# Moving the weight row's transpose and swapping two stages of the attention pipeline

## Chip, cores and metric

The kernel runs on one core of a Trainium2 chip. The metric is the device time of one execution in microseconds (us). In the rows, PE is TensorE's matmuls, PEld its weight loads, DVE VectorE, ACT ScalarE, POOL GpSimd, SP SyncE.

## What is computed

The reference is one inference step of a hybrid decoder layer: an input projection, two attention mixers for a prompt of 1024 tokens and for 32 sample tokens, an output projection and a convolutional feed-forward. The change touches the attention of the prompt alone. Per head it is

```python
logits = einsum(q, k) * ATT_SCALE + bias            # masked by causal distance / window
m = max(logits); p = exp(logits - m); s = sum(p)
out = (p @ v) / s                                    # for two of three kinds also times a sigmoid gate
```

Mixer A has 8 heads (one softmax over keys counted by how many of its three dilated windows hold them). Mixer B's 8 heads have a branch over all earlier keys and one over a window of 512, each multiplied by a gate, and summed into the rows of the compressed branch.

## The kernel before

`prompt_attention` is one stage of the program; the sample's attention is done ahead of it and `ffn` follows. Its work is cut in 12 items: 3 kinds (mixer A; mixer B over all keys; mixer B over the window) by 4 pairs of heads. An item has 8 units, one for each tile of 128 queries (`qt`), so there are `U` = 96 units. A unit reads `nk` tiles of 128 keys: 1, 2, ... 8 in the 8 items of the first two kinds, 1, 2, 3, 4, 5, 5, 5, 5 in the 4 items of the window kind. In what follows "step n" is the step of the pipeline in which a unit with n key tiles gets its scores.

A unit `u` goes through this:

- `scores` (TensorE): per chunk of up to 512 keys and per head of the pair one matmul with 64 rows of the array into `psS`, which holds two chunks. Chunk c waits for the logits of chunk c-2.
- `logits` (VectorE): adds the bias table into `L` (three units deep) and takes the maximum. `nm` is its negative.
- exp (ScalarE, line 794): in place in `L`, one instruction for each head, with the sum into `sm`.
- `reciprocals` (VectorE) and the weight row (GpSimd, lines 752 and 757): `rgB` holds 1/sum, times the gate, repeated over the 64 columns of each head.
- `transposes` (TensorE, line 693): the 2 nk blocks of 128x128 of `L`, and after them the block `rgB`, into `psT`, four blocks to a bank, three banks in a ring. So a unit takes ceil((2 nk + 1) / 4) banks. A bank waits until the bank three before it has been copied.
- copies to `PT` (three units deep): banks with number % 3 == 2 by VectorE (line 840), the others by ScalarE (line 788).
- `values` (TensorE, line 713): V with 64 columns of the array for each head, `PT` moving, summed in `psO`. It begins with waits for all copies of the unit and for `s_wt` of the unit before.
- `finish` (VectorE, line 852): `psO` times the transposed weight row, which it reads in the last block of `PT`, into `mixT`, or into `tmp`, which GpSimd adds to `mixT` (line 768).

Each engine has its own program, and runs it in order. All go through steps s = 0 to 98, and the order inside a step is written out by hand. Before the change:

- TensorE: `scores(s)`, `values(s-3)`, `transposes(s-2)`
- ScalarE: copies of unit s-2, exp of unit s
- VectorE: `logits(s)`, `copies(s-2)`, `reciprocals(s-1)`, `finish(s-3)`
- GpSimd: weight row of unit s, addition of unit s-4

Of the kernel before, what the change touches and what calls it, by code (L numbers as in the profile page):

```python
# [8 lines left out]
ALU = mybir.AluOpType  # L9
ACT = mybir.ActivationFunctionType  # L10
AXX = mybir.AxisListType.X

P = 128
# [521 lines left out]
def prompt_attention(nc, io, scr, mixT, wo, cv, s_mix, s_wo, s_cvl):  # L535
# [18 lines left out]
    for u in range(U):  # L554
        nk = parts(u)[5]
        chunk0.append(chunk0[-1] + -(-nk // 4))
        bank0.append(bank0[-1] + -(-(2 * nk + 1) // 4))

    def on_dve(bank):
        return bank % 3 == 2  # L560
# [5 lines left out]
    with ExitStack() as stack:  # L566
# [8 lines left out]
        V = m.sb("V", [P, 2, QT, P])  # L575
        T = m.sb("T", [P, 2, 2, SEQ])
        L = m.sb("L", [P, 3, 2, SEQ])
        PT = m.sb("PT", [P, 3, 2 * SEQ + P])
        mx = m.sb("mx", [P, U, 2, 2])
        mm2 = m.sb("mm2", [P, U, 2])  # L580
        nm = m.sb("nm", [P, U, 2])
# [1 line left out]
        rg = m.sb("rg", [P, U, 2])  # L583
        rgB = m.sb("rgB", [P, 4, 2, HD])
        tmp = m.sb("tmp", [P, 4, P])
        psS = m.ps("psS", [P, 2, 2, 512])
        psT = m.ps("psT", [P, 3, 512])
        psO = m.ps("psO", [P, 2, 2 * P])
# [15 lines left out]
        s_rg = m.sem("weight_ready")  # L604
        s_rr = m.sem("reciprocal_ready")
        s_pv = m.sem("pv_in_psum")
        s_wt = m.sem("weighted")
        s_o = m.sem("unit_added")
        block = m.block()
# [48 lines left out]
        @block.tensor  # L658
        def _(pe):
            def scores(u):  # L660
                it, ki, p, qt, j0, nk = parts(u)
                i = it % 2
                for c in range(chunk0[u], chunk0[u + 1]):
                    k0 = (c - chunk0[u]) * 512
                    w = min(512, nk * P - k0)
                    if c >= 2:
                        pe.wait_ge(s_lg, 2 * (c - 1))
                    for h in range(2):
                        r = slice(h * HD, h * HD + HD)
                        pe.matmul(psS[:, c % 2, h, 0:w], qT[r, i, qt * P:qt * P + P],  # L670
                                  kT[r, i, j0 * P + k0:j0 * P + k0 + w], start=True, stop=True).then_inc(s_qk, 1)

            def transposes(u):
                nk = parts(u)[5]
                if u == 0:
                    pe.wait_ge(s_id, 16)
                pe.wait_ge(s_ex, 2 * (u + 1))
                for b in range(bank0[u], bank0[u + 1]):
                    if b >= 3:
                        na, nd = copied(b - 2)  # L680
                        if on_dve(b - 3):
                            pe.wait_ge(s_cd, nd)
                        else:
                            pe.wait_ge(s_ca, na)
                    x0 = 4 * (b - bank0[u])
                    for x in range(x0, min(x0 + 4, 2 * nk + 1)):
                        j, h = x // 2, x % 2
                        if x < 2 * nk:
                            turned = L[:, u % 3, h, j * P:j * P + P]
                        else:  # L690
                            pe.wait_ge(s_rg, u + 1)
                            turned = rgB[:, u % 4, :, :].rearrange("p h d -> p (h d)")
                        mm = pe.transpose(psT[:, b % 3, (x - x0) * P:(x - x0) * P + P], turned, ident[:, :])  # L693
                    mm.then_inc(s_tr, 1)

            def values(u):
                it, ki, p, qt, j0, nk = parts(u)
                i = it % 2
                na, nd = copied(bank0[u + 1])
                pe.wait_ge(s_ca, na)  # L700
                if nd:
                    pe.wait_ge(s_cd, nd)
                if u:
                    pe.wait_ge(s_wt, u)
                if u == QT:
                    pe.wait_ge(s_gl, 32)
                    pe.matmul(psO[:, u % 2, 0:QT * 24], flip[:, :],
                              gates[:, :, :].rearrange("p t n -> p (t n)"), start=True, stop=True).then_inc(s_gf, 1)
                    pe.wait_ge(s_gs, 1)
                for j in range(nk):  # L710
                    for h in range(2):
                        v0 = h * HD if ki == 0 else 0
                        mm = pe.matmul(psO[h * HD:h * HD + HD, u % 2, 0:P], V[:, i, j0 + j, v0:v0 + HD],  # L713
                                       PT[:, u % 3, (2 * j + h) * P:(2 * j + h) * P + P],
                                       start=(j == 0), stop=(j == nk - 1))
                        if j == nk - 1:
                            mm.then_inc(s_pv, 1)

            for s in range(U + 3):
                if s < U:  # L720
                    if s % QT == 0:
                        it = s // QT
                        pe.wait_ge(s_ld[it % 2], 96 * (it // 2 + 1))
                        pe.wait_ge(s_qr, it + 1)
                    scores(s)
                if s >= 3:
                    values(s - 3)
                if 2 <= s < U + 2:
                    transposes(s - 2)

        @block.gpsimd
        def _(pool):
            def reverse(it):
                pool.wait_ge(s_ld[it % 2], 96 * (it // 2 + 1))
                if it >= 2:
                    pool.wait_ge(s_qk, 2 * chunk0[QT * (it - 1)])
                pool.tensor_copy(qT[:, it % 2, :].rearrange("p (t n) -> p t n", n=P),  # L737
                                 backwards(qL[:, it % 2, :], QT)).then_inc(s_qr, 1)

            reverse(0)  # L740
            for s in range(U + 4):
                if s % QT == QT - 2 and s // QT + 1 < NIT:
                    reverse(s // QT + 1)
                if s < U:
                    u = s
                    it, ki, p, qt, j0, nk = parts(u)
                    pool.wait_ge(s_rr, u + 1)
                    if u >= 4:
                        pool.wait_ge(s_tr, bank0[u - 3])
                    w = rg[:, u, :].unsqueeze(2).to_broadcast([P, 2, HD])  # L750
                    if ki == 0:
                        pool.tensor_copy(rgB[:, u % 4, :, :], w).then_inc(s_rg, 1)
                    else:
                        g0 = 6 * p + kinds[ki]["gate"]
                        if u == 4 * QT:
                            pool.wait_ge(s_gs, 1)
                        pool.tensor_tensor(rgB[:, u % 4, :, :], w,
                                           gsig[:, qt, g0:g0 + 4:3].unsqueeze(2).to_broadcast([P, 2, HD]),
                                           ALU.mult).then_inc(s_rg, 1)
                if s >= 4:  # L760
                    u = s - 4
                    it, ki, p, qt, j0, nk = parts(u)
                    if ki:
                        o = mixT[:, 4 + p, qt * P:qt * P + P]
                        pool.wait_ge(s_wt, u + 1)
                        if u == 4 * QT:
                            pool.wait_ge(s_mc, 16)
                        pool.tensor_tensor(o, o, tmp[:, u % 4, :], ALU.add).then_inc(s_o, 1)

        @block.scalar  # L770
        def _(act):
            for s in range(U + 3):
# [4 lines left out]
                if 2 <= s < U + 2:  # L777
                    u = s - 2
                    nk = parts(u)[5]
                    if u >= 3:  # L780
                        act.wait_ge(s_wt, u - 2)
                    for b in range(bank0[u], bank0[u + 1]):
                        if on_dve(b):
                            continue
                        x0 = 4 * (b - bank0[u]) * P
                        w = min(512, (2 * nk + 1) * P - x0)
                        act.wait_ge(s_tr, b + 1)
                        nc.scalar.activation(PT[:, u % 3, x0:x0 + w], psT[:, b % 3, 0:w], ACT.Copy).then_inc(s_ca, 1)  # L788
                if s < U:
                    w = parts(s)[5] * P  # L790
                    act.wait_ge(s_nm, s + 1)
                    for h in range(2):
                        x = L[:, s % 3, h, 0:w]
                        nc.scalar.activation(x, x, ACT.Exp, bias=nm[:, s, h:h + 1], scale=1.0,  # L794
                                             accum_out=sm[:, s, h:h + 1]).then_inc(s_ex, 1)

        @block.vector
        def _(dve):
# [31 lines left out]
            def copies(u):  # L830
                nk = parts(u)[5]
                for b in range(bank0[u], bank0[u + 1]):
                    if not on_dve(b):
                        continue
                    x0 = 4 * (b - bank0[u]) * P
                    w = min(512, (2 * nk + 1) * P - x0)
                    if u >= 3:
                        dve.wait_ge(s_wt, u - 2)
                    dve.wait_ge(s_tr, b + 1)
                    dve.tensor_copy(PT[:, u % 3, x0:x0 + w], psT[:, b % 3, 0:w]).then_inc(s_cd, 1)  # L840

            def finish(u):
                it, ki, p, qt, j0, nk = parts(u)
                dve.wait_ge(s_pv, 2 * (u + 1))
                w = PT[:, u % 3, 2 * nk * P:(2 * nk + 1) * P]
                if ki == 0:
                    o = backwards(mixT[:, p, qt * P:qt * P + P])
                else:
                    o = backwards(tmp[:, u % 4, :])
                    if u >= 4 * QT + 4:  # L850
                        dve.wait_ge(s_o, u - 3 - 4 * QT)
                dve.tensor_tensor(o, psO[:, u % 2, 0:P], w, ALU.mult).then_inc(s_wt, 1)  # L852

            for s in range(U + 3):
                if s < U:
# [2306 lines left out]
```

## Time and profile before

| | |
|---|---|
| median of 3 runs | 2439.15 us (2438.34 to 2441.35) |
| the profiled execution | 2439.15 us, its span from first to last instruction 2437.3 us |
| prompt_attention, first to last of its work | 1069.7 to 1421.3 us, 351.6 us |
| its engines' busy time | PE 336, PEld 236, DVE 236, ACT 237, POOL 72 us |
| TensorE's granted clock, whole span | 0.958 of full speed |

The span is shown by the profile in us from the first instruction. A busy span of PE holds the modelled end of each matmul, so 96% busy is not 96% of its peak.

### The profile page before, as it was taken

What the parts mean: (1) busy time and instruction counts of PE and PEld (TensorE: products, weight loads), DVE (VectorE), ACT (ScalarE), POOL (GpSimd) and SP (SyncE); (2) the same over time, 40 slices, a digit from 0 to 9 for tenths busy, and PEclk for the clock granted to TensorE, in tenths of its full rate; (3) what the DMA queues carried; (4) which work ended last, traced back from release to release, by engine and by line L of the source; (5) the groups of instructions that cost most, each with busy time, mean ns of one, the idle gap of its engine ahead of it and who ended that gap; (6) DMA issues with size and microseconds to landing.
All of it is one profiled execution on the core that took longest, in us unless ns stands there. A gap on an engine that the chain in (4) does not pass through costs nothing. (4 is left out here: it accounts for less than half of the span.)

```text
span 2437.3 us, 34859 instructions
## 1 busy us (share of the span) xinstructions
PE 2249.2 (92%) x13904; PEld 1468.8 (60%) x13904; DVE 979.5 (40%) x2346; ACT 567.7 (23%) x1186; POOL 463.9 (19%) x664
## 2 busy tenths in 40 slices
PE   7999998999769587869999989999999999999998
PEld 3445666666446355646666644588888888744443
DVE  3101002333223254446666732476777666400210
ACT  3000001333122133336666621110111101000100
POOL 1313311222000235301122210122232232000000
PEclk8999997999878799979999999999999999999999
DMA  6822114777286768742224232275665623600110
GB/s 226 241 75 78 48 39 155 295 279 279 88 278 244 288 249 333 307 161 87 79 79 135 76 95 69 95 236 196 207 225 190 225 87 88 225 0 1 63 38 17
DMA packets 162358, 376.32 MB, mean 154 GB/s; under 512 B 44230, under 2 KB 100910, under 8 KB 144271
## 3 DMA queue, kind: packets, MB, share of 16 engines
q1 hardware_dynamic: 128284, 148.68, 19.4%
q0 software_dynamic: 25216, 149.43, 15.9%
q10 hardware_dynamic: 8698, 75.99, 9.0%
q8 instruction: 111, 1.82, 0.3%
q14 instruction: 49, 0.40, 0.1%
HBM read 345.71 MB, written 99.65 MB: 183 GB/s over the span
## 5 line engine op out<-in xcount | busy, mean ns | idle before, releaser
L2667 PE MATMUL ff_ps<-ff_hx,ff_aw 128*128 128x264 f32 x2464 | 550.1, 386 | 0.9 <-DVE ff_hx L2906 0.9
L2667 PEld LDWEIGHTS ff_ps<-ff_hx,ff_aw 128*128 128x128 f32 x2464 | 467.3, 190 | 80.8 <-issue 1.2
L369 PE MATMUL in_ps<-in_w,in_xT 128*128 128x512 f32 (+1 forms) x512 | 199.6, 545 | 0.0
L814 DVE CUSTOM_DVE_ANT_0 pa_L<-pa_psS,pa_T 128x512 f32<-128x512 f32 (+3 forms) x288 | 138.9, 532 | 57.9 <-PE pa_psS L670 56.9
L369 PEld LDWEIGHTS in_ps<-in_w,in_xT 128*128 128x128 f32 x512 | 95.2, 190 | 93.6 <-issue 84.9
L794 ACT ACTIVATE pa_L<-pa_L,pa_nm 128x640 f32<-128x640 f32 (+3 forms) x192 | 141.6, 743 | 24.9 <-DVE pa_nm L824 23.9
L491 DVE TENSOR_SCALAR in_yout<-in_ps 128x512 f32<-128x512 f32 (+2 forms) x44 | 26.1, 592 | 300.3 <-PE in_ps L369 190.9
L670 PE MATMUL pa_psS<-pa_kT,pa_qT 64*128 64x512 f32 (+3 forms) x576 | 116.3, 510 | 18.4 <-POOL pa_qT L737 18.4
L1057 DVE COPY cmp_KT<-cmp_psT 128x512 f32<-128x512 f32 x128 | 88.5, 691 | 96.5 <-PE cmp_psT L973 95.0
L713 PE MATMUL pa_psO<-pa_PT,pa_V 128*64 128x128 f32 x1632 | 110.8, 279 | 11.9 <-DVE pa_tmp L852 4.3
L713 PEld LDWEIGHTS pa_psO<-pa_PT,pa_V 128*64 128x64 f32 x1632 | 88.6, 137 | 50.2 <-ACT pa_PT L788 28.8
L788 ACT ACTIVATE pa_PT<-pa_psT 128x512 f32<-128x512 f32 (+2 forms) x182 | 92.2, 543 | 108.1 <-PE pa_psT L693 106.4
L383 PE MATMUL in_ps<-in_xT,in_w 128*128 128x352 f32 x384 | 113.9, 459 | 0.0
L983 PE MATMUL cmp_psH<-cmp_KT,pre_w 64*64 64x512 f32 x1024 | 113.3, 592 | 0.0
L693 PE MATMUL pa_psT<-pa_ident,pa_L 128*128 128x128 f32 x816 | 112.6, 282 | 0.2 <-ACT pa_PT L788 0.2
L2626 PE MATMUL ff_ps<-ffn_G 128*128 128x512 f32 x256 | 111.7, 595 | 0.0
L2849 ACT ACTIVATE ff_work<-ff_work 128x1056 f32<-128x1056 f32 x22 | 23.8, 1084 | 369.0 <-DVE ff_work L3001 369.0
L3028 DVE TENSOR_TENSOR ff_work<-ff_ps,ff_work 128x512 f32<-128x512 f32 (+1 forms) x18 | 12.3, 685 | 238.0 <-PE ff_ps L2745 139.3
L1070 ACT ACTIVATE cmp_KT<-cmp_psT 128x512 f32<-128x512 f32 x128 | 76.4, 597 | 103.3 <-PE cmp_psT L973 103.2
L693 PEld LDWEIGHTS pa_psT<-pa_ident,pa_L 128*128 128x128 f32 x816 | 87.7, 141 | 19.6 <-issue 13.6
L2695 PE MATMUL ff_ps<-ff_hx,ffn_G 128*128 128x512 f32 x224 | 97.4, 592 | 0.0
L2092 PE MATMUL sb_psT<-sb_ident,sel_space 128*128 128x128 f32 x512 | 71.3, 286 | 28.3 <-ACT sel_space L2238 17.4
(380 smaller groups left out, 3008.0 us busy)
## 6 DMA issues: line engine op xcount, KB each, us to landing
out_new_a_k_s<-in_cache_a_k ACTq DMA_DIRECT2D x8, 4088.0 KB
out_new_a_v_s<-in_cache_a_v ACTq DMA_DIRECT2D x8, 4088.0 KB
ff_aw<-in_w_up SPq DMA_DIRECT2D x44, 512.0 KB, 7.3
in_w<-in_w_in SPq DMA_DIRECT2D x5, 2048.0 KB, 18.5
sel_space<-in_cache_a_k SPq DMA_DIRECT2D x8, 1024.0 KB
sel_space<-in_cache_a_v SPq DMA_DIRECT2D x8, 1024.0 KB
ff_hx<-in_w_down SPq DMA_DIRECT2D x14, 512.0 KB, 4.5
sel_space<-in_cache_a_k SPq DMA_DIRECT2D x24, 256.0 KB
```

The lines of the kernel that those rows point to most:

```text
L369: mm = pe.matmul(ps[0:n, b, 0:width], xT[:, k, t * P:t * P + n], w[:, ch % WBUF, k, 0:width], start=(k == 0), stop=(k == KC - 1))
L383: mm = pe.matmul(ps[:, b, 0:n], w[:, ch % WBUF, k, c * P:c * P + P], xT[:, k, r0:r0 + n], start=(k == 0), stop=(k == KC - 1))
L670: pe.matmul(psS[:, c % 2, h, 0:w], qT[r, i, qt * P:qt * P + P], kT[r, i, j0 * P + k0:j0 * P + k0 + w], start=True, stop=True).then_inc(s_q ...
L693: mm = pe.transpose(psT[:, b % 3, (x - x0) * P:(x - x0) * P + P], turned, ident[:, :])
L713: mm = pe.matmul(psO[h * HD:h * HD + HD, u % 2, 0:P], V[:, i, j0 + j, v0:v0 + HD], PT[:, u % 3, (2 * j + h) * P:(2 * j + h) * P + P], star ...
L788: nc.scalar.activation(PT[:, u % 3, x0:x0 + w], psT[:, b % 3, 0:w], ACT.Copy).then_inc(s_ca, 1)
L794: nc.scalar.activation(x, x, ACT.Exp, bias=nm[:, s, h:h + 1], scale=1.0, accum_out=sm[:, s, h:h + 1]).then_inc(s_ex, 1)
L814: dve.tensor_tensor_reduce(L[:, u % 3, h, 512 * x:512 * x + n], psS[:, c % 2, h, 0:n], T[:, it % 2, h, SEQ - w + 512 * x:SEQ - w + 512 * x ...
L983: mm = pe.matmul(psH[odd_t * HD:odd_t * HD + HD, p % 2, h, 0:w], pre.w1[r, kv, t + odd_t, :], x(r, odd_t), start=first, stop=last, tile_po ...
L2626: mm = pe.matmul(ps[:, j % 6, :], mixT[:, k, t * P:t * P + P], wo[:, k, half * 512:half * 512 + 512], start=(k == 0), stop=(k == KC - 1))
L2667: mm = pe.matmul(ps[:, bank_of(x, j, g), 0:H2], aw[:, j % 2, at, k, :], hx[:, bt, k, g * H2:g * H2 + H2], start=(k == 0), stop=(k == KH - 1))
L2695: mm = pe.matmul(ps[:, bank[i] + half, :], G[:, k, t * P:t * P + P], wd(k)[:, half * 512:half * 512 + 512], start=(k == 0), stop=(k == NFF ...
```

## The change

The transpose of the weight row is taken out of `transposes`. It now comes at the end of `values`, into the second half of the unit's `psO`, as a third increment of `s_pv`; a new ScalarE copy at the end of ScalarE's step brings it to a new tile `Rs` (four units deep), from which `finish` reads. A unit's transposes now take ceil(2 nk / 4) banks, and `PT` is one block shorter. TensorE's step becomes `scores(s)`, `transposes(s-2)`, `values(s-3)`. Waits for the end of `finish` that guarded `PT` now wait for `s_pv`.

```diff
-        bank0.append(bank0[-1] + -(-(2 * nk + 1) // 4))
+        bank0.append(bank0[-1] + -(-2 * nk // 4))
@@ tiles
-        PT = m.sb("PT", [P, 3, 2 * SEQ + P])
+        PT = m.sb("PT", [P, 3, 2 * SEQ])
+        Rs = m.sb("Rs", [P, 4, P])
@@ tensor, transposes
-                    for x in range(x0, min(x0 + 4, 2 * nk + 1)):
+                    for x in range(x0, min(x0 + 4, 2 * nk)):
                         j, h = x // 2, x % 2
-                        if x < 2 * nk:
-                            turned = L[:, u % 3, h, j * P:j * P + P]
-                        else:
-                            pe.wait_ge(s_rg, u + 1)
-                            turned = rgB[:, u % 4, :, :].rearrange("p h d -> p (h d)")
-                        mm = pe.transpose(psT[:, b % 3, ...], turned, ident[:, :])
+                        mm = pe.transpose(psT[:, b % 3, ...],
+                                          L[:, u % 3, h, j * P:j * P + P], ident[:, :])
@@ tensor, end of values
+                pe.wait_ge(s_rg, u + 1)
+                pe.transpose(psO[:, u % 2, P:2 * P], rgB[:, u % 4, :, :].rearrange("p h d -> p (h d)"),
+                             ident[:, :]).then_inc(s_pv, 1)
@@ tensor, the step
                     scores(s)
+                if 2 <= s < U + 2:
+                    transposes(s - 2)
                 if s >= 3:
                     values(s - 3)
-                if 2 <= s < U + 2:
-                    transposes(s - 2)
@@ gpsimd, weight row
-                        pool.wait_ge(s_tr, bank0[u - 3])
+                        pool.wait_ge(s_pv, 3 * (u - 3))
@@ scalar, copies
-                        act.wait_ge(s_wt, u - 2)
+                        act.wait_ge(s_pv, 3 * (u - 2))
-                        w = min(512, (2 * nk + 1) * P - x0)
+                        w = min(512, 2 * nk * P - x0)
@@ scalar, end of the step, behind exp
+                if s >= 3:
+                    u = s - 3
+                    act.wait_ge(s_pv, 3 * (u + 1))
+                    if u >= 4:
+                        act.wait_ge(s_wt, u - 3)
+                    nc.scalar.activation(Rs[:, u % 4, :], psO[:, u % 2, P:2 * P], ACT.Copy).then_inc(s_rs, 1)
@@ vector, copies (width and wait as on scalar), and finish
-                dve.wait_ge(s_pv, 2 * (u + 1))
-                w = PT[:, u % 3, 2 * nk * P:(2 * nk + 1) * P]
+                dve.wait_ge(s_rs, u + 1)
+                dve.wait_ge(s_pv, 3 * (u + 1))
-                dve.tensor_tensor(o, psO[:, u % 2, 0:P], w, ALU.mult).then_inc(s_wt, 1)
+                dve.tensor_tensor(o, psO[:, u % 2, 0:P], Rs[:, u % 4, :], ALU.mult).then_inc(s_wt, 1)
```

## Rows read from the trace of the kernel before

**Rows 1.** Busy time by stretch: PE, PEld, DVE, ACT, POOL, clock, DMA.

```profile
1069.70:1421.30 351.60, 336.07 (x3122) 236.04 (x3122) 235.95 (x1002) 236.75 (x569) 72.35 (x171) 0.99 0.30 91
```

**Rows 2.** Groups of instructions by line and shape, the attention stage.

```profile
L693 PE MATMUL pa_psT<-pa_ident,pa_rgB 128*128 128x128 f32 x96 | 27.2, 283 | 1.6 <-DVE pa_PT L840 1.6
...
L788 ACT ACTIVATE pa_PT<-pa_psT 128x128 f32<-128x128 f32 x13 | 3.5, 273 | 0.4 <-PE pa_psT L693 0.4
...
L788 ACT ACTIVATE pa_PT<-pa_psT 128x512 f32<-128x512 f32 x119 | 68.3, 596 | 86.7 <-PE pa_psT L693 86.1 <-DVE ffn_G L852 0.6
```

**Rows 3.** Timeline of PE in item 5; time in brackets is idle before.

```profile
1215.61 0.49 PE L670 MATMUL pa_psS<-pa_kT,pa_qT 64*128 64x128 f32 x4
1216.48 1.53 PE L713 MATMUL pa_psO<-pa_PT,pa_V 128*64 128x128 f32 x24 [0.38 <-DVE pa_tmp L852]
1217.94 1.84 PE L693 MATMUL pa_psT<-pa_ident,pa_L 128*128 128x128 f32 x14
...
1219.82 0.70 PE L670 MATMUL pa_psS<-pa_kT,pa_qT 64*128 64x256 f32 x4
...
1227.80 1.13 PE L670 MATMUL pa_psS<-pa_kT,pa_qT 64*128 64x512 f32 x4
1228.86 0.44 PE L713 MATMUL pa_psO<-pa_PT,pa_V 128*64 128x128 f32 x4
1229.23 0.66 PE L693 MATMUL pa_psT<-pa_ident,pa_L 128*128 128x128 f32 x4
1229.73 0.27 PE L693 MATMUL pa_psT<-pa_ident,pa_rgB 128*128 128x128 f32 x1
1229.93 1.35 PE L670 MATMUL pa_psS<-pa_kT,pa_qT 64*128 64x512 f32 x8
...
1245.13 0.33 PE L693 MATMUL pa_psT<-pa_ident,pa_rgB 128*128 128x128 f32 x1 [0.20 <-DVE pa_PT L840]
1245.39 0.49 PE L670 MATMUL pa_psS<-pa_kT,pa_qT 64*128 64x128 f32 x4
```

**Rows 4.** Timeline of DVE and ACT in step 8 of item 5.

```profile
1241.54 0.69 DVE L814 CUSTOM_DVE_ANT_0 pa_L<-pa_psS,pa_T 128x512 f32<-128x512 f32 x1 [0.55 <-PE pa_psS L670]
...
1244.31 0.17 DVE L824 TENSOR_SCALAR pa_nm<-pa_mm 128x2 f32<-128x2 f32 x1
...
1245.56 1.15 ACT L794 ACTIVATE pa_L<-pa_L,pa_nm 128x1024 f32<-128x1024 f32 x1
...
1245.85 0.27 DVE L852 TENSOR_TENSOR pa_tmp<-pa_psO,pa_PT 128x128 f32<-128x128 f32 x1
1246.09 0.29 DVE L814 CUSTOM_DVE_ANT_0 pa_L<-pa_psS,pa_T 128x128 f32<-128x128 f32 x1
...
1246.69 1.15 ACT L794 ACTIVATE pa_L<-pa_L,pa_nm 128x1024 f32<-128x1024 f32 x1
```

**Rows 5.** Timeline of DVE and ACT in step 4 of item 5.

```profile
1229.11 0.69 DVE L814 CUSTOM_DVE_ANT_0 pa_L<-pa_psS,pa_T 128x512 f32<-128x512 f32 x1 [1.37 <-PE pa_psS L670]
...
1230.45 0.17 DVE L824 TENSOR_SCALAR pa_nm<-pa_mx 128x2 f32<-128x2 f32 x1
...
1230.65 0.72 ACT L794 ACTIVATE pa_L<-pa_L,pa_nm 128x512 f32<-128x512 f32 x1
...
1231.38 0.71 ACT L794 ACTIVATE pa_L<-pa_L,pa_nm 128x512 f32<-128x512 f32 x1
```

**Rows 6.** Waits of TensorE in the attention stage, us in total, times, longest.

```profile
PEld pa_psO L713 <- ACT pa_PT L788: 28.8, 45, 1.0
```

**Rows 7.** The window kind's item 9, timeline of PE: its first and the next item's.

```profile
1333.03 0.49 PE L670 MATMUL pa_psS<-pa_kT,pa_qT 64*128 64x128 f32 x4
...
1358.67 0.49 PE L670 MATMUL pa_psS<-pa_kT,pa_qT 64*128 64x128 f32 x4
```

**Rows 8.** A stall at the gates: PE's timeline and the stretch behind it (columns as Rows 1).

```profile
1107.96 0.44 PE L713 MATMUL pa_psO<-pa_PT,pa_V 128*64 128x128 f32 x4 [1.89 <-ACT pa_gsig L775]
...
1109.70:1113.10 3.40, 3.40 (x22) 2.34 (x19) 2.37 (x13) 2.80 (x5) 0.39 (x2) 0.50 1.01 313
```

More of the change, by code:

```diff
@@ L606, in prompt_attention @@
         s_pv = m.sem("pv_in_psum")
+        s_rs = m.sem("weight_row_copied")
         s_wt = m.sem("weighted")
@@ L685, in transposes @@
                     x0 = 4 * (b - bank0[u])
-                    for x in range(x0, min(x0 + 4, 2 * nk + 1)):
+                    for x in range(x0, min(x0 + 4, 2 * nk)):
                         j, h = x // 2, x % 2
-                        if x < 2 * nk:
-                            turned = L[:, u % 3, h, j * P:j * P + P]
-                        else:
-                            pe.wait_ge(s_rg, u + 1)
-                            turned = rgB[:, u % 4, :, :].rearrange("p h d -> p (h d)")
-                        mm = pe.transpose(psT[:, b % 3, (x - x0) * P:(x - x0) * P + P], turned, ident[:, :])
+                        mm = pe.transpose(psT[:, b % 3, (x - x0) * P:(x - x0) * P + P],
+                                          L[:, u % 3, h, j * P:j * P + P], ident[:, :])
                     mm.then_inc(s_tr, 1)
@@ L835, in copies @@
                     x0 = 4 * (b - bank0[u]) * P
-                    w = min(512, (2 * nk + 1) * P - x0)
+                    w = min(512, 2 * nk * P - x0)
                     if u >= 3:
-                        dve.wait_ge(s_wt, u - 2)
+                        dve.wait_ge(s_pv, 3 * (u - 2))
                     dve.wait_ge(s_tr, b + 1)
```

## Prediction

> **What bounds the kernel now.** The windows come first: the attention stage takes 351.6 us, with PE busy for 336 and DVE and ACT for 236 and 237 each [rows 1]. So TensorE sets the pace and the other two have a third of their time to spare. The waits of TensorE come next: the largest that another engine ends is that of the values' weight loads for ScalarE's copies, 28.8 us in 45 waits [rows 6]. This is idle time of the weight load; part of it lies under scores still streaming. The timeline of PE is read third, since the pattern repeats in each item. Item 5 (mixer B over all keys) runs from 1215.61 to 1245.39, 29.78 us, and so do the other items of its shape within 0.1 us; a window item takes 1358.67 - 1333.03 = 25.64 us [rows 7]. The reader is to see in item 5 that the phases stand end to end, with waits only here and there: in step 1 the values of 6 key tiles start 0.87 us after the scores, where a step without a wait would need 0.42 (two passes of 0.11, 0.10 until the array changes its phase); step 4 has no wait at all (1.06 + 0.37 + 0.70 us) [rows 3]. Added up over item 5, I count 1.3 us of such waits: 0.45 in step 1, 0.2 in step 2, the rest where a bank of `psT` is not yet copied. That is what the new order can win at most, some 8 x 1.3 + 4 x 1.2 = 15 us.
>
> Last, the timelines of DVE and ACT [rows 4, 5]: I look at them for the chain from the logits through exp to the product in `finish`, because the change joins these engines in a new way.
>
> **Part 1, the transpose of the weight row.** It exists 96 times now and 96 times after [rows 2]. Inside a run of transposes it costs 0.11 us. In the one place where it stands alone, behind a wait, the next phase starts 1245.39 - 1245.13 = 0.26 us after it [rows 3]. After the change it always stands alone, between the values (64 columns of the array) and the scores (64 rows). The sum of a step is then larger by 0.26 - 0.11 = 0.15 us: 96 x 0.15 = 14 us of TensorE. Below, it can't be less than 0; above, a phase change of 0.20 us more (1229.73 to 1229.93) would make it 19 us. I take 14. The Trainium skill ("TensorEngine Tiling (Array Packing)", Tiling Modes, Key Properties) says that a change of tiling mode drains TensorE, which speaks against this part: by it the change pays a fourth drain in each step, the 14 us; by the count of instructions alone it would be 0.
>
> **Part 2, the banks.** For even nk one bank of a single block disappears, 40 in all (4 units in each of 8 items, 2 in each of 4). They cost ScalarE 0.27 us each [rows 2] and VectorE about as much; both have time. A bank that vanishes also ends a wait for its place. ScalarE gets 96 new copies of 128x128, 0.27 us each, 26 us [rows 2]: its busy time goes to some 250 of 350 us. As sheer work that is hidden by TensorE.
>
> **Part 3, the order.** With the transposes ahead of the values, a unit's copies have the values of another unit to hide under, and the waits of rows 6 go. By parts 1 to 3 alone the stage gets 14 us of work and loses up to 15 us of waits: nothing.
>
> **Part 4, where the new copy stands.** This decides. ScalarE's copy of the weight row for unit s-3 stands behind exp of unit s. `finish(s-3)` waits for it, and behind `finish(s-3)` VectorE's program has `logits(s+1)`. Exp of unit s itself waits for `logits(s)`. So the chain
>
> logits(s) -> exp(s), both heads -> weight row copy (s-3) -> finish(s-3) -> logits(s+1)
>
> is closed in each step, with nothing that overlaps. Before, `finish(s-3)` waited for TensorE alone and ran at the side of exp: in step 8 it starts at 1245.85 and the next logits at 1246.09, while exp runs from 1245.56 on and its second instruction starts at 1246.69 [rows 4].
>
> The chain's length, step 8: first logits to the end of `nm` 1244.48 - 1241.54 = 2.94, hand-over 0.03, two exps at the pitch 1246.69 - 1245.56 = 1.13, so 2.26; then the copy 0.27, hand-over 0.03, and finish to logits 1246.09 - 1245.85 = 0.24: 5.80 us with a hand-over of 0.03 more [rows 2, 4]. Step 4: 1230.62 - 1229.11 = 1.51, 0.03, 2 x 0.73, 0.57 = 3.57 us [rows 5]. Steps 5, 6 and 7 read in the same way give 4.36, 4.82 and 5.33. The five together are 23.9 us. Before, the same stretch, from the logits of step 4 at 1229.11 to those of the next step 1 at 1246.09, takes 16.98 us [rows 4, 5]. So it gets 6.9 us longer.
>
> The rest of the item, step 1 to the logits of step 4, takes 29.78 - 16.98 = 12.8 us now. In steps 1 to 3 the chain is short (some 2.1, 2.6 and 3.1 us) and TensorE sets the pace. But step 1 starts badly: the transposes of the unit with 7 key tiles (4 banks) need the first bank copied ahead of the fourth, and ScalarE comes to that copy only when exp of the long unit and the weight row are done, 0.27 us ahead of the moment F in which `finish` lets VectorE go. From F: -0.27 + 0.60 copy [rows 2] + 0.03, two blocks of the fourth bank 0.37, the values 1217.94 - 1216.48 = 1.46 [rows 3], the weight row 0.26: step 1 ends at F + 2.45. In one item of three the first bank is VectorE's (20 banks in an item now, 24 before, so the thirds rotate): it copies behind the logits, 1.05 us later; in another third this happens to the first bank of step 2, with 0.65. Mean: 0.57. Steps 2 and 3 take 7.98 us now (1219.82 to 1227.80) [rows 3], less 0.4 of waits and plus 2 x 0.15 are 7.9. Then 1.31 to the logits of step 4. Sum 2.45 + 0.57 + 7.9 + 1.31 = 12.2, 0.6 less than now. An item of the first two kinds changes by 6.9 - 0.6 = +6.3 us, eight by **+50 us**.
>
> A window item: the chain of step 4 and four of step 5, 3.57 + 4 x 4.36 = 21.0; then the values of 5 tiles behind `finish` 1.24 + 0.26 + 0.1 = 1.6; steps 2 and 3 by their phases 3.4 + 2.7; 1.4 to the logits of step 4: 30.1 us against 25.64 [rows 7]. Four such items: **+18 us**.
>
> **Part 5, the clock.** In step 1 PE has nothing to do from the third bank until F + 0.36, some 2.8 us (2.0 or less where VectorE's late copy breaks it up). The row of the gates has 1.89 us of idle PE, and behind it 3.40 us at a granted clock of 0.50, the level of 1.2 GHz [rows 8]. That costs at most half of the stretch, 1.7 us, where TensorE sets the pace, as it does in steps 1 to 3. I take 8 items x 1.7 x 0.6 = **+8 us**; the bounds are 0 and two such stretches in each item, 27 us. The other waits of PE in the chain, 0.6 to 1.0 us each, lie in steps in which PE has that much to spare.
>
> DMA: the loads of the next item wait for `s_wt`, the end of `finish`, which comes later, but the item is longer too; nothing stands behind them. GpSimd waits for `s_pv` of unit s-4, one step old. The unchanged rest of the program is 2439.15 - 351.6 us.
>
> **Sum.** 2439.15 (the profiled execution, which is also the median of the runs; 1.85 us lie around its span) + 50 + 18 + 8 = 2515 us.
>
> **The rivals.**
>
> - *The bare chain* (10%). If the steps 1 to 3 overlap with the chain better than I walked them, the floor remains: the sum of the chain over all steps, 8 x 31.7 + 4 x 28.8 = 369 us, and some 3 us to fill and empty it, against 351.6. That gives 2460 us. For it: each engine is idle for some time in each step. Against it: exp and the fourth bank's copy are on one engine.
> - *Between them* (10%): part of the copies come earlier than in my walk, 2465 to 2490.
> - *The clock stays low* (13%). The Trainium skill ("TensorE: Matmul & The Clock Gate", Part 1) says that the throttled state is the default and activity releases it. As a mechanism here: with a longer idle in each step, half clock would fall into the chain's steps too; by the bounds of part 5 this gives 2439 + 68 + 27 = 2534 us, and with TensorE slower than the chain in steps 5 to 8 up to 2560.
> - *TensorE still sets the pace* (4% faster, 3% the same). The other side: the waits of rows 6 vanish and the copy of the weight row is early enough. Then 2439 - 15 + 14 = 2438 us, and 2424 if the transpose alone costs no more than 0.11. It decides at the point where the chain is shorter than TensorE's step: with 3.57 to 5.80 us against 2.13 (step 4) to 5.15 (step 8) it is longer in each of the five. It would need exp and copy at less than half of their time in the rows.
>
> **Numbers.** The forecast has 60%, with its own range 2490 to 2535. The range 2468 to 2545 leaves out the other side, the bare chain and the far end of the low clock. Slower by over 0.2% (which is about what a measurement of this kernel can tell from no change): 93%; within 0.2%: 3%; faster: 4%.
>
> **What would show it.** The stage should take some 420 to 430 us, with busy times of DVE and ACT much as before and PE's share near 80%. VectorE's `finish` should have a wait for ScalarE, on ScalarE's new copy, in nearly each step from 4 on, and exp should start right behind `nm` of the same step. The values should wait for VectorE's product. The transposes of 7 tiles should show a long wait for a copy ahead of their fourth bank, and the granted clock of the stage should fall below 0.99. The copies' wait of 28.8 us should be gone. I am wrong if `finish` does not wait for the copy, or if TensorE's step hides the chain.

## The result: 2507 us, 2.75% slower

The changed kernel takes 2507.28 us (median of 4 runs, 2506.16 to 2515.3) against 2438.74 us before (2434.99 to 2441.35): ratio 1.0275, 95% interval 1.0251 to 1.0300, or +68.5 us. The profiled execution of the changed kernel was a short one, 2500.79 us with a span of 2499.0. Its attention stage takes 413.7 us against 350.7 (first scores to the last row of the stage's own tiles), 63 us more; its span is 61.7 us longer, so all of it is here and the rest of the program is as long as before.

The windows of the changed kernel: the stage, item 4 (from its first scores to those of item 5), item 5, and a stretch inside item 5 in which TensorE had half its clock (granted 0.50, 1.2 GHz). Columns as in [rows 1].

```profile
1068.70:1482.40 413.70, 353.91 (x3122) 239.41 (x3122) 237.00 (x989) 241.43 (x638) 72.58 (x171) 0.99 0.26 77
1201.89:1237.04 35.15, 30.50 (x273) 20.52 (x272) 19.73 (x83) 21.17 (x54) 4.80 (x11) 1.00 0.23 69
1237.04:1274.88 37.84, 31.90 (x273) 21.68 (x272) 20.71 (x84) 20.54 (x53) 7.50 (x17) 0.95 0.22 63
1243.10:1246.50 3.40, 3.40 (x28) 2.53 (x23) 0.64 (x3) 0.28 (x1) 0.81 (x2) 0.50 0.02 5
```

DVE and ACT are hardly busier than before, 237 and 241 us, and the stage is 63 us longer: what was added is waiting. The waits of the stage name it (engine, line, releaser; us in total, times, longest); the first line is from the kernel before, the others from the changed one:

```profile
ACT pa_L L794 <- DVE pa_nm L824: 23.9, 3, 23.0
...
ACT pa_L L795 <- DVE pa_nm L831: 143.5, 76, 23.0
...
DVE pa_tmp L859 <- ACT pa_Rs L802: 99.0, 64, 3.0
DVE ffn_G L859 <- ACT pa_Rs L802: 54.5, 32, 3.0
```

All 96 products of `finish` (line 859) wait for ScalarE's new copy (line 802), 153.5 us together, and exp (line 795) waits 143.5 us for the maximum where it waited 23.9 before (23.0 us of both are one wait, the stage's first). The two engines take turns. Step 8 of item 4 with the edges of its neighbours shows one full turn:

```profile
1235.11 0.29 DVE L859 TENSOR_TENSOR pa_tmp<-pa_psO,pa_Rs 128x128 f32<-128x128 f32 x1 [1.72 <-ACT pa_Rs L802]
1235.31 0.68 DVE L821 CUSTOM_DVE_ANT_0 pa_L<-pa_psS,pa_T 128x512 f32<-128x512 f32 x1
...
1235.54 1.31 PE L711 MATMUL pa_psO<-pa_PT,pa_V 128*64 128x128 f32 x20 [0.52 <-DVE pa_tmp L859]
...
1238.07 0.17 DVE L831 TENSOR_SCALAR pa_nm<-pa_mm 128x2 f32<-128x2 f32 x1
...
1238.27 1.15 ACT L795 ACTIVATE pa_L<-pa_L,pa_nm 128x1024 f32<-128x1024 f32 x1 [2.23 <-DVE pa_nm L831]
...
1239.42 1.13 ACT L795 ACTIVATE pa_L<-pa_L,pa_nm 128x1024 f32<-128x1024 f32 x1
...
1240.55 0.25 ACT L802 ACTIVATE pa_Rs<-pa_psO 128x128 f32<-128x128 f32 x1
...
1240.84 0.29 DVE L859 TENSOR_TENSOR pa_tmp<-pa_psO,pa_Rs 128x128 f32<-128x128 f32 x1 [1.93 <-ACT pa_Rs L802]
1241.05 0.28 DVE L821 CUSTOM_DVE_ANT_0 pa_L<-pa_psS,pa_T 128x128 f32<-128x128 f32 x1
```

From the logits of step 8 to those of the next step 1 are 1241.05 - 1235.31 = 5.74 us, with nothing between them but the chain; the prediction had 5.80. In [rows 4] the product at 1245.85 stood between two exps and waited for neither. TensorE's values hang on the product (0.52 us).

Step 1 of item 4 is the other place, in TensorE's timeline, with step 2's first scores as its end:

```profile
1201.89 0.49 PE L672 MATMUL pa_psS<-pa_kT,pa_qT 64*128 64x128 f32 x4
1202.32 1.09 PE L690 MATMUL pa_psT<-pa_ident,pa_L 128*128 128x128 f32 x8
1203.74 0.66 PE L690 MATMUL pa_psT<-pa_ident,pa_L 128*128 128x128 f32 x4 [0.33 <-DVE pa_PT L847]
1206.19 0.44 PE L690 MATMUL pa_psT<-pa_ident,pa_L 128*128 128x128 f32 x2 [1.80 <-ACT pa_PT L789]
1206.57 1.53 PE L711 MATMUL pa_psO<-pa_PT,pa_V 128*64 128x128 f32 x24
1208.03 0.33 PE L717 MATMUL pa_psO<-pa_ident,pa_rgB 128*128 128x128 f32 x1
1208.29 0.70 PE L672 MATMUL pa_psS<-pa_kT,pa_qT 64*128 64x256 f32 x4
```

The fourth bank of the 7-tile unit waits 1.80 us for the copy of the first. The row of line 717 is the weight row standing alone: the next phase follows 0.26 us after it, as in the one such place of [rows 3].

### The profile page after: what moved, and what is told of

It reads as the page before. It is cut to its first block and busy times, and to the rows that moved or that the text cites. A ratio compares the mean times of both kernels' runs of the same rounds, so it can differ in the third digit from the quotient of the medians.

```text
span 2499.0 us, 34990 instructions
## 1 busy us (share of the span) xinstructions
PE 2268.6 (91%) x13904; PEld 1475.1 (59%) x13904; DVE 977.2 (39%) x2333; ACT 572.6 (23%) x1255; POOL 466.1 (19%) x664
## 5 line engine op out<-in xcount | busy, mean ns | idle before, releaser
L795 ACT ACTIVATE pa_L<-pa_L,pa_nm 128x640 f32<-128x640 f32 (+3 forms) x192 | 142.0, 741 | 143.7 <-DVE pa_nm L831 143.5
L2099 PE MATMUL sb_psT<-sb_ident,sel_space 128*128 128x128 f32 x512 | 72.2, 290 | 28.8 <-ACT sel_space L2245 15.0
L383 PEld LDWEIGHTS in_ps<-in_xT,in_w 128*128 128x128 f32 x384 | 72.8, 190 | 40.5 <-issue 0.2
```

The costliest lines, as they stand in the source:

```text
L383: mm = pe.matmul(ps[:, b, 0:n], w[:, ch % WBUF, k, c * P:c * P + P], xT[:, k, r0:r0 + n], start=(k == 0), stop=(k == KC - 1))
```

## The experiments

Each ratio is against runs of the kernel before on the same chip. Their median was 2437.19 us for the first four experiments below, 2432.42 for the old order with the copy ahead of exp and for the changed kernel again, and 2435.45 for the four others.

**The copy ahead of exp.** The new ScalarE copy goes between the copies of unit s-2 and exp of unit s.

```diff
 # scalar, behind the copies of unit s-2
+                if s >= 3:
+                    u = s - 3
+                    ... the two waits and the copy of the weight row, unchanged
                 if s < U:
                     ... exp of unit s
-                if s >= 3:
-                    ... the copy of the weight row
```

> The changed kernel, with ScalarE's copy of the weight row moved from behind exp to ahead of it, between the copies of unit s-2 and exp of unit s; nothing else. Theory (the closed chain logits, exp, copy, finish, logits): the chain is cut, TensorE sets the pace again, and only step 1 waits, since exp of the long unit now starts 0.4 us into step 1 and ScalarE comes to the first bank of the 7-tile unit late (about 1.5 us in two items of three). Stage some 357 us, time 2446 us (2436 to 2458); the wait of finish for the copy falls from 153.6 us to under 60. Rival 1 (the extra phase of the array or the swapped order costs the time): it stays above 2485. Rival 2 (the 26 us of added work on ScalarE cost it): it stays above 2490.

Measured: 2444.18 us, ratio 1.0032 (1.0019 to 1.0046). That is 7.0 us above the kernel before on this chip: the same instructions on the same engine, one place earlier, give back about 61 of the 68.5 us. The stage:

```profile
1067.45:1422.90 355.45, 344.74 (x3122) 236.22 (x3122) 239.75 (x989) 248.68 (x638) 72.43 (x171) 0.99 0.30 89
```

ScalarE is even busier (249 us), so its load is no cause; the array's fourth phase and the new order are both still in. The product's waits for the copy fall to 65.4 us (55 times), not quite below the 60 expected.

**The copy on VectorE.** No engine but TensorE feeds `finish`.

```diff
 # vector, finish; ScalarE's copy is taken out
-                dve.wait_ge(s_rs, u + 1)
                 dve.wait_ge(s_pv, 3 * (u + 1))
+                dve.tensor_copy(Rs[:, u % 4, :], psO[:, u % 2, P:2 * P]).then_inc(s_rs, 1)
+                dve.wait_ge(s_rs, u + 1)
```

> The changed kernel, with the weight row copied by VectorE, in finish, ahead of the product; ScalarE has no such copy. Theory of the chain: finish hangs on TensorE alone again; copy and product (0.6 us) lie under the scores of the next step. Only step 1 waits, some 0.6 us for the first bank of the 7-tile unit. 2441 us (2432 to 2450). Rival 1 (extra phase or order): above 2485. Rival 3 (any copy between values and finish costs, wherever it stands): 96 x 0.3 us and more, 2468 or above.

Measured: 2437.24 us, ratio 1.0003 (0.9991 to 1.0016): the whole loss is gone, with 28 us more work on VectorE than in the changed kernel (265 us busy in a stage of 350.6). In step 1 of item 4 the fourth bank's wait is down to 0.34 us:

```profile
1187.73 1.53 PE L690 MATMUL pa_psT<-pa_ident,pa_L 128*128 128x128 f32 x12
1189.60 0.44 PE L690 MATMUL pa_psT<-pa_ident,pa_L 128*128 128x128 f32 x2 [0.34 <-ACT pa_PT L789]
```

**The order alone.** The kernel before with `transposes(s - 2)` ahead of `values(s - 3)`, and nothing else of the change.

```diff
                     scores(s)
+                if 2 <= s < U + 2:
+                    transposes(s - 2)
                 if s >= 3:
                     values(s - 3)
-                if 2 <= s < U + 2:
-                    transposes(s - 2)
```

> The kernel before, with TensorE's order alone changed: scores, transposes, values. The weight row stays in the transposes and there is no new copy. Theory: no chain, and no fourth phase in a step (96 x 0.15 us saved against e2); the values no longer wait for copies; step 1 waits some 0.6 us for a bank. 2430 us (2422 to 2440), a little faster than before. Rival (the swapped order itself costs, since the transposes come before exp and the copies are through): slower than before, above 2445.

Measured: 2434.32 us, ratio 0.9991 (0.9977 to 1.0005). Inside the range, but no gain that can be told. The trace shows where it stays: items of the window kind take 24.5 us against 25.6 before, but most of the first two kinds 30.3 against 29.8. In step 8 of each of them the last block waits for the bank that VectorE copies only behind the logits of 8 key tiles:

```profile
1205.92 1.53 PE L693 MATMUL pa_psT<-pa_ident,pa_L 128*128 128x128 f32 x12
1208.89 0.33 PE L693 MATMUL pa_psT<-pa_ident,pa_rgB 128*128 128x128 f32 x1 [1.44 <-DVE pa_PT L840]
```

**The old order with the copy behind exp.** The changed kernel with values ahead of transposes again (the reverse of the diff above).

> The changed kernel with TensorE's old order: scores, values, transposes. The weight row's transpose at the end of values and ScalarE's copy behind exp stay. Theory of the chain: it is closed as before, steps 4 to 8 still take 23.9 us, and step 1 ends later behind it, since values and transposes both follow: 2510 us (2495 to 2525). Rival (the order costs the time): 2440 to 2465.

Measured: 2581.45 us, ratio 1.0602 (1.0582 to 1.0622), 71 us above what I expected. I was wrong about this kernel. Its step 8 shows a longer chain:

```profile
1257.71 0.27 ACT L802 ACTIVATE pa_Rs<-pa_psO 128x128 f32<-128x128 f32 x1
1258.01 0.29 DVE L859 TENSOR_TENSOR pa_tmp<-pa_psO,pa_Rs 128x128 f32<-128x128 f32 x1 [2.34 <-ACT pa_Rs L802]
...
1258.45 1.31 PE L711 MATMUL pa_psO<-pa_PT,pa_V 128*64 128x128 f32 x20 [1.51 <-DVE pa_tmp L859]
...
1259.69 0.33 PE L717 MATMUL pa_psO<-pa_ident,pa_rgB 128*128 128x128 f32 x1
1259.86 1.36 PE L690 MATMUL pa_psT<-pa_ident,pa_L 128*128 128x128 f32 x11
...
1260.99 0.60 ACT L789 ACTIVATE pa_PT<-pa_psT 128x512 f32<-128x512 f32 x1 [3.01 <-PE pa_psT L690]
```

The product releases the values, the transposes stand behind them, ScalarE's copies wait for the transposes (3.01 us), and exp stands behind the copies. So the loop runs through TensorE as well. The stage of this run:

```profile
1065.75:1558.30 492.55, 352.21 (x3122) 250.79 (x3122) 237.65 (x989) 240.05 (x638) 72.24 (x171) 0.95 0.22 65
```

It takes 79 us more than in the changed kernel, and the loop is not all of that: TensorE's granted clock is 0.95 here against 0.99. There are 41 us of half clock in this stage against 7; at 1.3 to 1.6 us for 3.4 us of it, as measured below, I estimate the difference at 13 to 16 us. Item 4 has no half clock in either kernel, and takes 40.16 us against 35.15. In the changed kernel the new order takes the transposes out of this loop: given the copy behind exp, the swap saves some 75 us (2581.45 - 2437.19 = 144.3 us above the kernel before, against 68.5), clock included.

**The old order with the copy ahead of exp.** Both edits together, to test this reading.

> The changed kernel with TensorE's old order (scores, values, transposes) and with ScalarE's copy of the weight row ahead of exp: the run with the old order gave 2581 us. Theory formed on its trace: there the chain is longer by one more loop (finish, values of the next unit, transposes, ScalarE's copies, exp, weight row copy, finish). With the copy ahead of exp, exp leaves both loops: 2455 us (2440 to 2470). Rival (the fourth phase in the old order costs by itself): above 2500.

Measured: 2442.53 us, ratio 1.0040 (1.0023 to 1.0057), inside the expected range; the stage's granted clock is 0.99 again. One instruction's place is worth 134 us here (144.3 us above the kernel before, against 2442.53 - 2432.42 = 10.1).

**An extra copy behind exp, and the same ahead of it.** The changed kernel with 96 copies of the identity into a tile `Xs` that nobody reads.

```diff
 # run 1: behind exp
+                    nc.scalar.activation(Xs[:, s % 4, :], ident[:, :], ACT.Copy)
                     nc.scalar.activation(Rs[:, u % 4, :], psO[:, u % 2, P:2 * P], ACT.Copy).then_inc(s_rs, 1)
 # run 2: ahead of exp
+                if s >= 3:
+                    nc.scalar.activation(Xs[:, s % 4, :], ident[:, :], ACT.Copy)
                 if s < U:
                     ... exp of unit s
```

> The changed kernel with 96 further ScalarE copies of 128x128 (the identity, into a tile that nobody reads), each behind exp and ahead of the copy of the weight row. A copy behind another instruction takes ScalarE about 0.2 us more. Theory of the chain: steps 4 to 8 of the 12 items, 60 steps, get longer by that, 12 us: 2519 us (2514 to 2526), and nothing in steps 1 to 3. Rival (ScalarE's sheer load of work costs the time): the same as the next run. Rival (the chain is not what sets these steps): no change, 2507.

> The changed kernel with the same 96 extra ScalarE copies, but each ahead of exp, where ScalarE waits for the maximum (143.5 us of such waits). Theory of the chain: they lie in that wait in steps 4 to 8; in step 1 they can delay exp a little, which is not on the path: 2508 us (2504 to 2512). Rival (load of work): as much as the run with the copies behind exp.

Measured: 2513.97 us behind (1.0322, 1.0309 to 1.0335) and 2508.05 us ahead (1.0285, 1.0262 to 1.0308). The first is at the foot of its expected range, the second as expected. The place is worth 6 us by the medians and 9 us by the ratios, where I expected 11; the ends of the two intervals leave anything from 0 to 18 us open. The steps themselves are sharper. ScalarE in step 8 with the copy behind exp:

```profile
1242.72 1.14 ACT L797 ACTIVATE pa_L<-pa_L,pa_nm 128x1024 f32<-128x1024 f32 x1
...
1243.86 0.29 ACT L804 ACTIVATE pa_Xs<-pa_ident 128x128 f32<-128x128 f32 x1
1244.06 0.26 ACT L805 ACTIVATE pa_Rs<-pa_psO 128x128 f32<-128x128 f32 x1
```

It moves the copy of the weight row by 1244.06 - 1243.86 = 0.20 us. Steps 5, 6, 7 and 8 of item 4, from first scores to first scores, take 4.06, 4.50, 5.13 and 5.67 us against 3.86, 4.29, 4.93 and 5.47 in the changed kernel: 0.20 or 0.21 each. Ahead of exp they take 3.86, 4.29, 4.93 and 5.47 again. So the chain does set these steps. I had expected nothing in steps 1 to 3; behind exp, step 1 of items without half clock gets longer by 0.2 us too (6.58 against 6.39 in item 4). In the profiled executions the stage takes 428.9 us behind exp, with three stretches of half clock in the first eight items, and 419.0 ahead of it, with five. What these stretches do to a time is the next run's subject.

**The changed kernel again.**

> The changed kernel once more, for another profiled execution. Theory: the span differs from the 2499.0 us of the first one by the number of half-clock stretches that fall in step 1 of the items of the first two kinds, about 2.2 us for each beyond two; the items without one take 35.1 to 36.7 us as before. Rival: every item is a little different.

Measured: 2501.75 us (two runs, 2492.3 and 2511.2), ratio 1.0282 (1.0231 to 1.0332), and for the profiled execution a span of 2509.4 us. Items 1, 2, 4, 5 and 7 of this execution had half clock in their step 1 or 2: five stretches of 3.4 us against two (items 5 and 7) in the first. Item 4 and its stretch here, to set against the rows of the result:

```profile
1207.78:1244.50 36.72, 32.07 (x273) 21.54 (x272) 19.72 (x83) 21.17 (x54) 4.81 (x11) 0.95 0.22 66
1212.90:1216.30 3.40, 3.40 (x25) 2.31 (x21) 0.55 (x3) 1.08 (x6) 0.30 (x1) 0.50 0.02 5
```

36.72 - 35.15 = 1.57 us, not the 2.2 expected; item 2 has 1.47. Of the items with a stretch in neither execution, all but item 0 agree within 0.05 us (item 3 takes 35.62 and 35.61, item 6 takes 35.62 in both). Three stretches and item 0, 0.9 us longer, make 5.3 of the 10.4 us between the two executions; 2.1 lie ahead of the stage and 3.0 behind it.

**The order, with other banks for VectorE.** The kernel before with the new order and VectorE on the banks with number % 3 == 0.

```diff
     def on_dve(bank):
-        return bank % 3 == 2
+        return bank % 3 == 0
     def copied(bank):
-        return bank - bank // 3, bank // 3
+        return bank - (bank + 2) // 3, (bank + 2) // 3
```

> The kernel before, with TensorE's new order (scores, transposes, values), and with VectorE copying the banks with number % 3 == 0 in place of == 2. In the run with the order alone, step 8 of each item of the first two kinds had one wait of 1.6 us: the fourth bank of the 6-tile unit waits for the first, which VectorE copies behind the logits of 8 key tiles. With the banks shifted, that first bank is ScalarE's. Theory: an item of these kinds takes 29.0 us in place of 30.3 (0.3 to 0.6 us come back as a wait in step 1), a window item 24.5: 2425 us (2418 to 2432), faster than before. Rival: the wait moves to another step and nothing is won, 2434.

> The kernel before in its old order, with VectorE copying the banks with number % 3 == 0 in place of == 2: the control for the run with both. It ends the 0.37 us wait in step 8, and may bring one of that size in another step: 2436 us (2431 to 2441), no change that can be told.

Measured: 2423.45 us, ratio 0.9942 (0.9928 to 0.9956) for both edits, and 2433.69 us, 0.9986 (0.9974 to 0.9998) for the banks alone. The stage (without GpSimd's last addition, 0.6 us) and item 4 of the kernel with both:

```profile
1072.98:1407.00 334.02, 331.75 (x3122) 234.00 (x3122) 244.78 (x1003) 233.60 (x568) 71.88 (x170) 0.99 0.32 96
1182.86:1211.79 28.93, 28.82 (x275) 20.27 (x273) 21.28 (x86) 19.95 (x49) 4.80 (x11) 1.00 0.29 83
```

An item takes 28.93 us against 29.79 before, and PE is busy for 28.82 of them. This is the fastest version of the study, 12 us by the medians and 0.6% by the ratio under the kernel before, though each edit alone is worth 3 us or less: it takes the idea of the order from the change and leaves the weight row where it was.

## Why the prediction came out as it did

The forecast was 2515 us, the measurement 2507; +76 was worked out and +68.5 came. The mechanism was right, and one term, the +50 us of eight items, was too large. In the first profiled execution the eight items without their half clock get 40 us (50 in the sum), the four window items 20 (18) and the clock 3 (8): 63 in place of 76. That execution, 2500.79 us, is 6.5 us shorter than the median, so the sum looks better against the median than its terms do.

- *Part 1, the transpose standing alone: shown.* The next phase follows 0.26 us after line 717. Step 4 without a wait takes 2.28 us in the changed kernel (1218.50 - 1216.22 in item 4) against 2.13 before, the 0.15 us of the sum. The Trainium skill ("TensorEngine Tiling (Array Packing)", Tiling Modes, Key Properties) says that a change of tiling mode drains TensorE; by that rule the fourth change of mode in a step costs time though no instruction is added, and the trace agrees.
- *Parts 1 to 3 together, nothing: shown* by the run with the copy on VectorE, 1.0003, which has the fourth phase, the fewer banks and the new order, and nearly so with ScalarE's work too by the copy ahead of exp, 1.0032, where step 1 of item 4 takes 5.27 us against 4.38 with the copy on VectorE. The waits that part 3 counted, up to 15 us, were there: with order and banks changed the stage takes 334.7 us against 350.7. But the order alone did not reach them, since it brought the wait in step 8. ScalarE's busy time went to 241 us, where part 2 had some 250.
- *Part 4, the closed chain: shown* by moving one instruction (2507 to 2444, and 2581 to 2443 in the old order) and by the 0.20 us that an extra one adds to each of steps 5 to 8. Its size: from logits to logits, steps 4 to 8 of item 4 take 3.47, 4.29, 4.77, 5.25 and 5.73 us, where I had 3.57, 4.36, 4.82, 5.33 and 5.80; that is 23.5 us in place of 23.9. The rest of the item is as I walked it. In item 2 VectorE has the first bank of step 1, in item 3 the first bank of step 2, in item 4 neither. Items 4, 2 and 3 take 35.15, 36.50 and 35.61 us undisturbed, where my terms give 35.6, 36.6 and 36.2. The mean is 6.0 above the 29.79 of before, not 6.3.
- *Where part 4 was mis-sized: "eight by +50 us".* I counted the full amount for all eight items, and called the items of this shape equal within 0.1 us; before the change the first two took 22.38 and 33.82 us. The first has no long unit ahead of its step 1 and got 24.55 - 22.38 = 2.2 us. The second got 36.51 - 33.82 = 2.7 us, since before it held the 1.89 us stall and the half clock of [rows 8]; in the changed kernel PE waits 0.42 us for the gates there, and no half clock follows. The eight give 43 us in the first profile, half clock included. The window items give 19.7, the forecast 18; the first of them has 6.8 us, since its step 1 is that of a long item, the other three 4.2 to 4.4.
- *Part 5, the clock: right in place, its size not fixed.* It was put at 0.6 stretches an item at 1.7 us, 8 us in all; the two profiles have two and five in eight items, at 1.3 to 1.6 us each, 3 to 7 us. All of them follow the idle PE of step 1; none lies in steps 5 to 8, with their waits of 0.5 to 0.6 us. The rival with a low clock throughout would need them there. The Trainium skill ("TensorE: Matmul & The Clock Gate", Part 1) says that activity releases the throttle; the trace agrees in that each stretch of half clock in this stage stands behind idle PE.
- *What would show it.* The product waits in each step, exp starts behind `nm`, and the values wait for the product: all in the rows. Three figures missed: the stage takes 414 to 419 us and not 420 to 430, PE's busy share is 86%, not near 80, and the granted clock of the stage is 0.99 as before in the first profile (0.97 in the second). The 0.42 us of a step 1 without a wait is right (1202.32 - 1201.89 = 0.43 in the rows above), but the terms in its brackets add up to 0.32. The values' waits for copies fell from 28.8 to 3.5 us.
- *The rivals.* The other side is out: where the chain exceeds TensorE's step, it sets the step. The bare chain is out as well: it would have left the stage at 372 us, and the case between the two ended at 2490.

Not tried: a kernel in which ScalarE's copy keeps its place and `finish` moves behind the next logits. The values wait for `finish` of the unit before, so I expect them to wait longer there.

## What to carry to other kernels

A new instruction costs little by its own time and much by its place: before adding one, follow who waits for it and what stands behind that waiter, until the path comes back to the engine that it is on. If the loop closes within one step of the pipeline, its sum is the step's lower bound, whatever the engines' busy shares say. When a swap of order is bundled with such an edit, measure it alone; here it held a gain that a fixed assignment of banks was hiding.

## What the runs showed of the hardware

A single 128x128 transpose between two phases with other tilings takes TensorE 0.26 us, in a run of its own kind 0.11 us. An idle stretch of 1.80 us in PE, in step 1 of item 4, was followed by 3.4 us of half clock in one execution of the changed kernel and by none in another. Where such a stretch came, it cost 1.3 to 1.6 us. No run here shows whether `finish` could do without the copy; the Trainium skill ("PSUM — Partial Sum Buffer", Specifications (TRN2)) says that a VectorE instruction takes at most one tensor input from PSUM.
